# Projection of a decoder layer: x scaled before the product, root and shift applied after it

## The edit

In the product, x is now multiplied by the column's factor alone, norm gain times (1 + scale). The reciprocal root of each token and the row that the shift adds, shift times the weights, are applied to the product when VectorE reads it out of PSUM. The chunks come in the order v, k, k, q, q, v. The first four units run side by side, block by block of the contraction, in the four PSUM banks; the first seven units are copied out by ScalarE and completed in SBUF later. Groups have 512 tokens, and `w_ada`'s first columns and x are loaded in halves of the contraction, in runs of 2 KB. All early columns of `w_ada` are summed by VectorE. The rows of x, from which the roots come, are loaded after the first weights, in 18 loads of one tile. The diff, cut to its core:

```diff
-    for chunk, (kind, half) in enumerate((k, h) for k in "kqv" for h in range(D // BANK)):
+    for chunk, (kind, half) in enumerate((("v", 0), ("k", 0), ("k", 1), ("q", 0), ("q", 1), ("v", 1))):
-    GT = 256
+    GT = BANK
+    PEND = 7
+    ROWS_BEFORE_X = 8
...
 (sync)
-                for m in range(EARLY):
-                    load_ada(m)
-                    if m == SCALES - 2:
-                        load_rows(sp, 0)
-                    if m == SCALES:
-                        load_x(sp, 0)
-                for d in range(RAW):
-                    load_w(0, d)
+                for half in range(2):
+                    load_ada(2 * half)
+                    load_ada(2 * half + 1)
+                    load_x(sp, 0, half)
+                    load_w(0, range(half * RAW, (half + 1) * RAW))
+                for n in range(ADA_BUFS, 2 * EARLY):
+                    load_ada(n)
...
 (gpsimd)
-                for g in range(2, GROUPS):
-                    load_rows(pool, g)
-                    load_x(pool, g)
+                for half in range(2):
+                    load_x(pool, 1, half)
+                pool.wait_ge(ada_in[ADA_BUFS - 1], 16 * 2)
+                for half in range(2):
+                    load_x(pool, 2, half)
+                for n in range(ROWS_BEFORE_X):
+                    load_rows(n)          # the first two wait for half of chunk 0's shift row
+                for half in range(2):
+                    load_x(pool, 3, half)
+                for n in range(ROWS_BEFORE_X, STAT_TILES):
+                    load_rows(n)
...
 (scalar)
+                for d in range(DB):
+                    scaled_hi(0, d)       # h_hi = x * affine, one block of 512 tokens
+                    split(0, d)
+                for d in range(DB):
+                    scaled_hi(1, d)
+                act.wait_ge(row_out, 16)
+                for u in units[:PEND - 1]:
+                    held(u)               # PSUM to SBUF, as it is
+                for d in range(DB):
+                    scaled_hi(2, d)
+                held(units[PEND - 1])
+                for n in range(ROWS_BEFORE_X):
+                    row_squares(n)
+                shift_copy(0)
...
+                for d in range(DB):
+                    scaled_hi(3, d)
+                for n in range(ROWS_BEFORE_X, STAT_TILES):
+                    row_squares(n)
...
 (vector)
+                def shifted(chunk, blocks):
+                    for d in blocks:
+                        shift = keep.mod[:, d:d + 1]
...
+                            a = nc.vector.scalar_tensor_tensor(out=shift_w[:], in0=raw(d), scalar=shift, in1=shift_w[:],
+                                                               op0=ALU.mult, op1=ALU.add)
...
+                def whole(u):
...
+                    dve.wait_ge(root_ok, at // 2 + 1)
...
+                    nc.vector.scalar_tensor_tensor(out=output_of(u) if u.kind == "v" else kn[:], in0=src,
+                                                   scalar=root[:, at:at + 1], in1=shift_b[:], op0=ALU.mult, op1=ALU.add
+                                                   ).then_inc(whole_ok, 1)
...
+                for d in range(HB):
+                    scaled_lo(0, d)
+                    split(0, d)
+                sum_early(1)
+                affine(1)
+                for d in range(HB, DB):
+                    scaled_lo(0, d)
+                    split(0, d)
+                for d in range(DB):
+                    scaled_lo(1, d)
...
+                sum_early(2)
+                sum_early(3)
+                shifts(0)
+                shifted(0, range(HB))
+                for d in range(DB):
+                    scaled_lo(2, d)
+                shifts(1)
+                shifted(0, range(HB, DB))
+                for u in units:
...
+                    if u.chunk == 0:
+                        if u.tile % 2 == 0:
+                            roots(u.tile // 2)
+                        if u.n == 2 * GN + 2:
+                            for d in range(DB):
+                                scaled_lo(3, d)
...
 (tensor)
+                for d in range(DB):
+                    if d == HB:
+                        early_columns(1)
+                    pe.wait_ge(hlo_ok, d + 1)
+                    pe.wait_ge(w_lo_ok, d + 1)
+                    for u in units[:4]:
+                        mm = block_of(u, d)
...
 (product: what frees the bank)
-                            pe.wait_ge(kn_ok, before.n + 1)
+                    if before < PEND:
+                        pe.wait_ge(pend_ok, before + 1)
+                    else:
+                        pe.wait_ge(whole_ok, before + 1)
```

More of the change, by code:

```diff
@@ L189, with __init__ @@
 class Unit:
-    def __init__(self, n, chunk, kind, head, tile, first, last):
-        self.n, self.chunk, self.kind, self.head, self.tile, self.first, self.last = n, chunk, kind, head, tile, first, last
+    def __init__(self, n, of_kind, chunk, kind, head, tile, first, last):
+        self.n, self.of_kind, self.chunk, self.kind = n, of_kind, chunk, kind
+        self.head, self.tile, self.first, self.last = head, tile, first, last
 def projection_units():
-    units = []
-    for chunk, (kind, half) in enumerate((k, h) for k in "kqv" for h in range(D // BANK)):
+    units, normed = [], 0
+    for chunk, (kind, half) in enumerate((("v", 0), ("k", 0), ("k", 1), ("q", 0), ("q", 1), ("v", 1))):
         tiles = TILES if kind == "q" else S // P
         for t in range(tiles):
-            units.append(Unit(len(units), chunk, kind, half * (BANK // P), t, t == 0, t == tiles - 1))
+            units.append(Unit(len(units), normed, chunk, kind, half * (BANK // P), t, t == 0, t == tiles - 1))
+            normed += kind != "v"
     return units
@@ L211, in project @@
 def project(nc, ins, keep, scr, shared):
-    GT = 256
+    GT = BANK
     GN = GT // P
     GROUPS = S // GT
[L220 to L223, removed]
+    HB = DB // 2
     ADA_BUFS = 4
-    RAW = 4
+    EARLY_COLUMN = (D, D + BANK, 0, BANK)
+    EARLY = len(EARLY_COLUMN)
+    EJ = BANK // P
+    LATE_N = 256
+    LATES = 4 * D // LATE_N
+    LJ = LATE_N // P
+    PARTS = 4
+    RAW = DB // 2
     ROWS = -(-DIAG // BANK)
-    HALVES = 2
-    HB = DB // HALVES
     MAPS = BANK // HD
     COLUMN = {"k": D, "q": 0, "v": 2 * D}
[L231 to L234, removed]
+    PEND = 7
+    SPREAD_AFTER = 8
+    SUM_AFTER = {5: 2, 7: 3}
     units = projection_units()
-    values = [u for u in units if u.kind == "v"]
     W_CHUNKS = units[-1].chunk + 1
-    V0 = values[0].n
+    LAST_V = units[-1].n - (S // P - 1)
     HAND_ON = units[-8].n
-    ROWS_DONE = S // P - 4
-    LATE_0 = S // P + 2
-    LATE_AT = {LATE_0 + 2 * m: EARLY + m for m in range(CHUNKS - EARLY)}
+    TOKENS = S // P
+    STAT_TILES = TOKENS + TILES
+    PAIRS = STAT_TILES // 2
+    ROWS_BEFORE_X = 8
+    lasts = [u.n for u in units if u.last]
+    slots = [n for n in range(TOKENS - 1, units[-1].n) if n not in lasts[1:3]]
+    LATE_AT = {n: divmod(k, 2) for k, n in enumerate(slots[:2 * LATES])}
+    LATE_SUM_AFTER = {n + 1: m for n, (m, half) in LATE_AT.items() if half == 1}
+    LATE_LOAD_AT = {n - 2: m for n, (m, half) in LATE_AT.items() if half == 0}
     with ExitStack() as ctx:
@@ L348, in columns, with raw, group, pend @@
             return slice(COLUMN[u.kind] + u.head * P, COLUMN[u.kind] + u.head * P + BANK)
+        def raw(d):
+            if d < RAW:
+                return xr[:].rearrange("p t (h n) -> p (t h) n", n=BANK)[:, d]
+            return w_raw[:, d - RAW]
         def stored(eng, u):
[L352 to L366, removed]
-            if g:
[L368 to L378, removed]
+            eng.wait_ge(done_out[u.n % 2], 16 * (u.n // 2))
+        def group(h, g, d):
+            return h[:, g // 2, d, g % 2 * GT:(g % 2 + 1) * GT]
+        def pend(u):
+            return group(whole_h, GROUPS - 1, u.n)
+        def output_of(u):
+            return pend(u) if u.n < PEND else done[:, u.n % 2]
+        def x_part(d):
+            return xg[:, d // HB, d % HB]
+        def load_x(eng, g, half):
+            if g:
+                eng.wait_ge(hlo_ok, DB * (g - 1) + HB * (half + 1))
+            eng.dma_start(xg[:, half], x_v[:, half * HB:(half + 1) * HB, g * GT:(g + 1) * GT]
+                          ).then_inc((x_next_in if g else x_in)[half], 16)
         with nc.Block() as block:
@@ L401, in load_w @@
+                    at = slice(2 * D + m * LATE_N, 2 * D + (m + 1) * LATE_N)
+                    sp.dma_start(late[:, m % 2], ada_v[:, :, at]).then_inc(late_in[m % 2], 16)
+                def load_w(chunk, blocks):
                     if chunk:
                         sp.wait_ge(w_lo_ok, chunk * DB)
[L403 to L407, removed]
+                        sp.wait_ge(shift_ok, chunk * DB)
+                    for d in blocks:
+                        if chunk == 1 and d < RAW:
+                            sp.wait_ge(xsq_ok, STAT_TILES)
```

(195 more changed lines are left out.)

480 lines of the change are left out of this document (198 added, 282 removed).

## The computation

```python
mod = silu(c) @ w_ada + b_ada                   # 1024 x 6144: shift1, scale1, gate1, shift2, scale2, gate2
def rms_norm(x, gain):
    y = x * lax.rsqrt(jnp.mean(x * x, axis=-1, keepdims=True) + RMS_EPS)
    return y * gain
h = rms_norm(x, norm_mix) * (1.0 + scale1) + shift1         # x is 2048 x 1024
q, k, v = jnp.split(h @ w_qkv, 3, axis=-1)                  # w_qkv is 1024 x 3072
q = rms_norm(q.reshape(S, HEADS, 2, 64), q_gain) * 64 ** -0.5
k = rms_norm(k.reshape(S, HEADS, 2, 64), k_gain)
```

## The kernel as it stood

| what | value |
|---|---|
| median of 3 runs | 867.02 us (865.1 to 883.86) |
| profiled execution, its own time | 864.5 us |
| span of its slowest core | 862.5 us (cores 849.4 to 862.5) |
| TensorE matmul busy | 792.8 us (92%) |
| VectorE busy | 455.9 us (53%) |
| ScalarE busy | 338.1 us (39%) |
| GpSimd busy | 44.9 us (5%) |
| DMA | 149.31 MB, mean 173 GB/s |
| TensorE matmul, busy tenths in the first 8 of 40 slices | 3 9 4 9 8 9 9 9 |

### Its profile

The page is one execution under the profiler, slowest core; times in us unless marked ns, Lnnn a source line. Parts: engine busy times, 40 slices in busy tenths (PEclk is TensorE's granted clock), DMA queues, the critical chain, the costliest instruction groups (busy, mean ns, idle before and its releaser), DMA issues. The chain is left out here.

```text
span 862.5 us, 10659 instructions; the slowest of 8 cores (849.4 to 862.5 us)
## 1 busy us (share of the span) xinstructions
PE 792.8 (92%) x4049; PEld 644.7 (75%) x4049; DVE 455.9 (53%) x896; ACT 338.1 (39%) x578; POOL 44.9 (5%) x35
## 2 busy tenths in 40 slices
PE   3949899999999999999999867999996899999998
PEld 3747688887788988888887524665675899999997
DVE  2436887535546856302000266887857555555554
ACT  1416766432224431013111162657754544444441
POOL 0023110000000000000000000000225000000000
PEclk9999999999999999999999997999999999999999
DMA  8974774384342986411177585889752476666621
GB/s 218 273 217 156 232 244 135 98 244 124 96 147 74 273 265 193 147 49 50 49 123 103 189 228 204 294 260 303 243 162 111 127 215 185 188 181 190 193 91 49
DMA packets 113463, 149.31 MB, mean 173 GB/s; under 512 B 8340, under 2 KB 87253, under 8 KB 111317
## 3 DMA queue, kind: packets, MB, share of 16 engines
q1 hardware_dynamic: 109344, 135.30, 53.5%
q0 software_dynamic: 3264, 12.58, 4.2%
q10 hardware_dynamic: 806, 0.77, 0.4%
HBM read 129.55 MB, written 19.08 MB: 172 GB/s over the span
## 5 line engine op out<-in xcount | busy, mean ns | idle before, releaser
L842 PE MATMUL ps_p<-w_hi,h_hi 128*128 128x512 f32 x544 | 219.5, 403 | 3.0 <-ACT done L563 1.5
L842 PE MATMUL ps_p<-w_hi,h_lo 128*128 128x512 f32 x544 | 213.3, 392 | 0.0
L842 PE MATMUL ps_p<-w_lo,h_hi 128*128 128x512 f32 x544 | 212.9, 391 | 0.0
L842 PEld LDWEIGHTS ps_p<-w_hi,h_hi 128*128 128x128 f32 x544 | 106.9, 197 | 23.6 <-ACT done L563 1.9
L842 PEld LDWEIGHTS ps_p<-w_hi,h_lo 128*128 128x128 f32 x544 | 106.8, 196 | 20.9
L842 PEld LDWEIGHTS ps_p<-w_lo,h_hi 128*128 128x128 f32 x544 | 107.2, 197 | 18.9
L563 ACT COPY done<-ps_p 128x512 f32<-128x512 f32 x32 | 18.6, 587 | 149.2 <-PE ps_p L842 101.0
L1743 PE MATMUL ps_h<-h_hi,w_hi 128*128 128x256 f32 x256 | 71.8, 280 | 1.2 <-PEq L1395 1.2
L1705 DVE TENSOR_TENSOR w_lo<-w_raw,w_hi 128x2048 fp32r<-128x2048 f32 x15 | 34.4, 2294 | 71.3 <-ACT w_hi L1673 71.3
L1743 PE MATMUL ps_h<-h_lo,w_hi 128*128 128x256 f32 x256 | 71.7, 280 | 0.0
L1743 PE MATMUL ps_h<-h_hi,w_lo 128*128 128x256 f32 x256 | 71.7, 280 | 0.0
(11 more groups left out here) (165 smaller groups left out, 1194.9 us busy)
## 6 DMA issues: line engine op xcount, KB each, us to landing
w_raw<-in_mlp_w SPq DMA_DIRECT2D x32, 1024.0 KB, 8.0
ada_late<-in_w_ada SPq DMA_DIRECT2D x16, 1024.0 KB, 6.2
bias<-bias_row SPq DMA_DIRECT2D x8, 2048.0 KB, 13.5
ada_early<-in_w_ada SPq DMA_DIRECT2D x8, 1024.0 KB, 15.6
k_t<-done SPq DMA_DIRECT2D x32, 256.0 KB, 3.1
v<-done SPq DMA_DIRECT2D x32, 256.0 KB, 2.5
k_keys<-k_t SPq DMA_DIRECT2D x32, 256.0 KB, 5.7
v_keys<-v SPq DMA_DIRECT2D x32, 256.0 KB, 7.8
```

The lines of the kernel that those rows point to most:

```text
L842: mm = nc.tensor.matmul(ps[u.n % 4][:], h[:, d, tokens], w[:, d], start=(d == 0 and k == 0), stop=(d == DB - 1 and k == 2))
```

## On the chip

The kernel now needs 6.2% more time.

The change made the kernel slower: its time is 1.0624 of the time before (95% interval 1.0572 to 1.0675). Undisturbed runs took 914.54 and 922.91 us, against 865.1 and 867.02 us before; in other runs of both kernels one die was slowed as a whole, and the ratio leaves them out. The profiled run took 914.54 us.

The account below looks back on a forecast made before the run. The prediction took TensorE to bound the projection once its units run. A 45 us gain from the earlier start, less 8 us for late roots and 8 us for the shift row, left 29 us: 838 us, range 822 to 851 us.

Parts of the forecast that it names:

- The earlier start: Start of the projection: first product at 28 us, fifth unit at about 54 us instead of 99.8, a gain of 45 us.
- Roots that come late: First chunk: 18 row tiles at 1.05 us of ScalarE; from the twelfth unit PSUM waits for roots, some 8 us lost.
- The shift row on VectorE: VectorE, per chunk 8 blocks of 0.75 us: room in chunks of 16 units, hardly in the q chunks; 8 us lost.
- The way to the other side: PSUM held some 20 us in first chunk, five chunk changes wait 6 us each: 50 us, 872 us; slower: chance 0.07.

## Looking back

### Why the prediction was wrong

The main cause of the measured outcome: after the change a product can be completed only when its tokens' roots and its chunk's shift row are there, and both come late; and the k and q units' squares were moved into the output buffer, where they wait for a store. These three cost about 90 us, against the 36 us that the earlier start gives. With rows, roots and shift row left out and the squares written into PSUM the kernel took 0.959 of the time before; with all three in, 1.062. Taken out one after the other they gave back 24 us (squares), 32 us (shift row) and 34 us (roots). Taken out singly, the roots gave back 38 us, the shift row 38 us and the squares 24 us, in sum 10 us more than together. That excess fits the first chunk, where one wait can need both (the row's sums for the second chunk stood behind weights that the rows had held up), so that either one, left out, takes part of the same time away; no run separates it.

- *The earlier start, forecast as 45 us.* Right in kind, and 36 us in size. The first product came at 24.0 us, earlier than the 28 us forecast. The fifth unit came at 63.7 us instead of 54: the second half of the scale columns was summed only by 40.7 us, and TensorE stood for 5.5 and 2.7 us in the middle of the four units side by side. After them it stood for another 4.4 us for ScalarE's copies out of PSUM, which stood in ScalarE's queue behind x of the second group. That group landed at 60.6 us.
- *Roots that come late, forecast as 8 us of waits in the first chunk.* This is the step that failed most, together with the next: 34 to 38 us. The forecast had the right wait, PSUM freed only with a root from the twelfth unit on, and counted 18 tiles at the price of ScalarE's square, 1.05 us each (1.06 us measured). It did not follow them to what releases the first load: the rows share their place with the first weights, so the load was issued at 81.7 us, behind the first half of the shift row. The roots of eight tiles were done at 109.2 us. Then a second wave came that the forecast did not have: seven units were completed and stored at once, while the last group of x, held up behind the rows, was still being loaded, and each store took 7.2 us to land (3.2 us with the rows left out). The parts of that group, whose place the waiting units held, had to wait for those stores until 122.6 us. The weights of the second chunk had to wait for the last rows, until 160 us. With rows and roots left out the second chunk began at 136.5 us instead of 173 us.
- *The shift row on VectorE, forecast as 8 us.* 32 to 38 us. The price of one operation was right (0.75 us). "It has room" was read from VectorE's share of busy time over a chunk, 61% before, and that was the wrong number: the program puts the sums at the end of a chunk, ahead of the last unit's eviction in VectorE's queue and beside the splitting of the next weights. In the k chunks that is by order alone (the next weights were issued from 176.7 us on and summed from 269.7 us); at the end of the first chunk the sums wait for them, and in the q chunks they land less than 10 us ahead of the sums. With one block in eight summed in the later chunks, and every wait kept, 32 of the 38 us came back; so it is VectorE's time at that place, and hardly the hops to TensorE and ScalarE.
- *Squares in the output buffer: not in the forecast at all.* 24 us. In the full diff it is one line, the destination of an activation, which the cut shown ahead leaves out. Before, only the last operation on a unit waited for the store of two units earlier; after, the second one does, and six more steps follow it. At the changes of chunk those stores stand behind 2 MB of weight loads in the queue that issues both: waits of 7 to 9 us.
- *The clock, not in the forecast.* It fell with the waits: 0.75 in the mean between 107 and 173 us, and 0.98 to 1.00 from the fifth unit up to the last chunk once the three causes were taken out. It added to the loss (after the wait of 15.6 us nine products took 3.9 us, where the next nine took 2.1 us), and was no cause of its own.
- *The way to the other side* named two of the three mechanisms, PSUM held for 20 us in the first chunk and 6 us lost at each change of chunk, 872 us. It was given a small chance, and even it was over 40 us too low.

### What to carry to other kernels

Where a factor or a row is moved behind a product, the product's PSUM waits for it: follow that factor back to the first load and to what frees that load's place, before its price per tile is multiplied. An engine that is 60% busy over a stage may have no room at the one place where the new work can run; look at the stretch around the change of weights, not at the share of the stage. And read every destination in a diff: a scratch result that goes into a buffer with a store behind it takes over all waits of that store.

### What the runs showed of the hardware

Runs of 2 KB did not load faster than runs of 1 KB: from 10 to 20 us the DMA engines were fully busy in both kernels, with 308 GB/s after and 304 GB/s before.

Seven stores of 256 KB issued at once, beside loads of x, took 7.2 us each to land (median), where the later stores of single units took 2.4 us; the DMA share in that stretch (110 to 120 us) was 1.06 at 367 GB/s. With the rows left out the same seven, with no load beside them, took 3.2 us. With the shift row left out and the squares in PSUM, where the last of the seven went out by itself at 111.4 us beside such loads, that one store took 9.7 us: the slow stores go with the loads beside them, and not with their number.

After the wait of 15.6 us TensorE's matmuls of 512 columns started 0.43 us apart, its lower level of 1.2 GHz, and later in the same unit 0.23 us apart, the level of 2.4 GHz. The starts after the waits of 4.4, 7.0 and 11.3 us look the same. The Trainium skill describes the same on its page "TensorE: Matmul & The Clock Gate", under "HAM oscillation — how this bites in real kernels": a kernel whose TensorE keeps waiting for data falls back to the lower clock again and again and pays for each return; the traces here agree, with a mean granted clock of 0.94 on the slowest core after the change, 0.99 before, and 0.975 with the three causes left out.
